# Spreading per-token factors by TensorE's transposing mode, from reciprocals written 64 times each

## The edit

Both turns use `transpose` (TensorE's transposing mode, against the same identity) in place of a plain product. In `spread` the operand and the count stay: four times a column broadcast to 128. In the attentions the operand used to be one head's column broadcast to 64 columns, one product per head; now VectorE's reciprocal reads each head's sum 64 times through a broadcast and writes 64 equal columns, `rden` grows from 8 to 512 columns, and TensorE turns 128 columns, two heads, at once. The similar `q_spread` of the second block is left as it was.

```diff
-        rden = own("rden", [P, 8])
+        rden = own("rden", [P, T])
...
             def spread(vals, col, bank):
                 for blk in range(NQB):
-                    last = nc.tensor.matmul(ps[bank][:, blk * P:(blk + 1) * P],
-                                            vals[:, col + blk:col + blk + 1].to_broadcast([P, P]), ident,
-                                            start=True, stop=True)
+                    last = nc.tensor.transpose(ps[bank][:, blk * P:(blk + 1) * P],
+                                               vals[:, col + blk:col + blk + 1].to_broadcast([P, P]), ident)
...
-                    for hh in range(n_heads):
-                        half = slice(HD * (hh % 2), HD * (hh % 2) + HD)
-                        last = nc.tensor.matmul(ps[r_bank][half, hh // 2 * P:(hh // 2 + 1) * P],
-                                                rden[:, hh:hh + 1].to_broadcast([P, HD]), ident, start=True, stop=True)
+                    for pair in range(n_heads // 2):
+                        two = slice(pair * P, (pair + 1) * P)
+                        last = nc.tensor.transpose(ps[r_bank][:, two], rden[:, two], ident)
                     last.then_inc(r_done, 1)
...
-                        nc.vector.reciprocal(rden[:, 0:n_heads], den[:, last // n_heads % 2, 0:n_heads]).then_inc(rden_ready, 1)
+                        each = den[:, last // n_heads % 2, 0:n_heads].unsqueeze(2).to_broadcast([P, n_heads, HD])
+                        nc.vector.reciprocal(rden[:, 0:width].rearrange("p (h e) -> p h e", e=HD), each).then_inc(rden_ready, 1)
```

## What the kernel has to compute

```python
y_a = mla_mixer(...)            # 8 heads, all 512 keys:  softmax(q k^T) v
y_b = dilated_mixer(...)        # 4 heads, three dilations joined:  e / den, then sum over groups
y_c = neighbourhood_mixer(...)  # 8 heads
x = x + merged(y_a, y_b, y_c) @ w_o[l]
h = rms_norm(x, g_ffn[l])       # x * rsqrt(mean(x*x) + eps) * g, one factor per token
x = x + (silu(h @ w1[l]) * (h @ w3[l])) @ w2[l]
```

## The kernel as it stood

| | |
|---|---|
| Median of three runs | 2486.15 us |
| Runs | 2490.54, 2486.11, 2486.15 us |
| Span of the profiled execution | 2489.7 us |
| Own time of the profiled execution | 2490.54 us |
| TensorE busy (PE) | 2449.2 us, 98% |
| TensorE weight load (PEld) | 1980.2 us, 80% |
| GpSimd busy (POOL) | 1821.6 us, 73% |
| VectorE busy (DVE) | 1070.7 us, 43% |
| ScalarE busy (ACT) | 683.6 us, 27% |
| Mean granted TensorE clock | 0.991 |

### One profiled run, no edit

How to read it: one execution, slowest core, us unless ns; L and a number is a source line. 1 busy time by engine, 2 the same in 40 slices (tenths; PEclk the granted TensorE clock), 3 DMA queues, 4 the chain that set the end, 5 groups by cost and what they waited for, 6 DMA issues and landing times.

```text
span 2489.7 us, 38364 instructions
## 1 busy us (share of the span) xinstructions
PE 2449.2 (98%) x12667; PEld 1980.2 (80%) x12667; DVE 1070.7 (43%) x1715; ACT 683.6 (27%) x1330; POOL 1821.6 (73%) x2371
## 2 busy tenths in 40 slices
PE   9999999999999999999999999999999999999998
PEld 7776777888888888877687888888888887778876
DVE  5657453224222224547735222421213717572475
ACT  4445223112201003526415111210102414323251
POOL 6688667778777778768866777787878666657654
PEclk9999999999999999999999999999999999989999
DMA  4333312333323323333421323332322222112211
GB/s 147 93 111 116 139 60 73 99 92 94 99 94 95 99 93 95 96 98 111 162 76 45 98 92 95 93 101 93 99 95 88 86 85 77 31 48 86 84 35 68
DMA packets 65525, 226.58 MB, mean 91 GB/s; under 512 B 7552, under 2 KB 14208, under 8 KB 64896
## 3 DMA queue, kind: packets, MB, share of 16 engines
q1 hardware_dynamic: 63824, 221.19, 28.1%
q10 hardware_dynamic: 1584, 3.86, 0.5%
HBM read 222.93 MB, written 2.10 MB: 90 GB/s over the span
## 4 chain that ended last, share of the span: by engine, by line
PE 43%; POOL 29%; issue 21%; DMA 2%; POOLq 2%; ACT 1%; DVE 1%; SPq 0%; DVEq 0%; ACTq 0%
PE ps L641 12%; PE ps L643 11%; PE ps L642 11%; POOL wlo L505 10%; POOL whi L503 8%; POOL raw L531 3%; POOL pool_tick L502 3%; POOL ada_acc L533 3%; DMA raw<-w_abc 2%; POOL prob L547 2%; PE ps L794 1%; PE ps L759 1%; POOLq L504 1%; ACT ps L1524 1%; PE ps L1223 1%
## 5 line engine op out<-in xcount | busy, mean ns | idle before, releaser
L505 POOL TENSOR_TENSOR wlo<-raw,whi 128x512 fp32r<-128x512 f32 (+1 forms) x700 | 937.0, 1339 | 56.0
L641 PE MATMUL ps<-h,whi 128*128 128x512 f32 (+1 forms) x1952 | 769.3, 394 | 6.9 <-POOL wlo L505 3.5
L643 PE MATMUL ps<-h,wlo 128*128 128x512 f32 (+1 forms) x1952 | 762.6, 391 | 0.0
L642 PE MATMUL ps<-h,whi 128*128 128x512 f32 (+1 forms) x1952 | 762.5, 391 | 0.0
L502 POOL TENSOR_TENSOR pool_tick<-one 128x1 f32<-128x1 f32 x700 | 157.6, 225 | 497.2 <-PE ps L643 436.3
L641 PEld LDWEIGHTS ps<-h,whi 128*128 128x128 f32 (+1 forms) x1952 | 367.0, 188 | 86.8 <-issue 6.2
L503 POOL CAST whi<-raw 128x512 fp32r<-128x512 f32 (+1 forms) x700 | 435.9, 623 | 0.0
L643 PEld LDWEIGHTS ps<-h,wlo 128*128 128x128 f32 (+1 forms) x1952 | 366.8, 188 | 78.3
L642 PEld LDWEIGHTS ps<-h,whi 128*128 128x128 f32 (+1 forms) x1952 | 367.2, 188 | 75.5
L641 PE MATMUL ps<-y,whi 128*128 128x512 f32 x608 | 238.4, 392 | 0.2
L643 PE MATMUL ps<-y,wlo 128*128 128x512 f32 x608 | 236.9, 390 | 0.0
(11 more groups left out here) (330 smaller groups left out, 3270.9 us busy)
## 6 DMA issues: line engine op xcount, KB each, us to landing
raw<-w SPq DMA_DIRECT2D x120, 512.0 KB, 3.5
raw<-w_abc SPq DMA_DIRECT2D x68, 512.0 KB, 3.5
raw<-w_ada SPq DMA_DIRECT2D x48, 512.0 KB, 3.5
raw<-w_gate SPq DMA_DIRECT2D x48, 512.0 KB, 3.5
raw<-w_in SPq DMA_DIRECT2D x44, 512.0 KB, 3.5
raw<-w_pac SPq DMA_DIRECT2D x16, 512.0 KB, 3.6
raw<-w_o SPq DMA_DIRECT2D x16, 512.0 KB, 3.5
raw<-w_out SPq DMA_DIRECT2D x16, 512.0 KB, 3.5
```

The source lines that it names most:

```text
L505: pool.tensor_tensor(wlo[:, s, r], raw[:, s, r], whi[:, s, r].bitcast(F32), ALU.subtract).then_inc(made, 1)
L641: nc.tensor.matmul(out, whi[:, s, w], moving[:, c, :], start=(c == 0), stop=False)
L642: nc.tensor.matmul(out, whi[:, s, w], rest[:, c, :], start=False, stop=False)
L643: last = nc.tensor.matmul(out, wlo[:, s, w], moving[:, c, :], start=False, stop=(c == n - 1))
```

## Forecast, written ahead of the run

The prediction took TensorE, busy 98% of the span, to bound the kernel. Waits of 24 and 11 us less 12 us of saved TensorE time made about 23 us slower, 2509 us, range 2495 to 2521.

## Timing with the edit

Change in run time: +1.6%.

| | before | after |
|---|---|---|
| Median | 2488.35 us (4 runs) | 2526.7 us (4 runs) |
| Ratio after / before | | 1.0157 (95% interval 1.0145 to 1.0169) |
| Span of the profiled execution | 2489.7 us | 2525.7 us |
| TensorE busy | 2449.2 us | 2451.3 us |
| VectorE busy | 1070.7 us | 1103.2 us |

The change makes the kernel 1.57% slower, some 39 us (0.0157 x 2488 us), with 204 TensorE records fewer (12667 to 12463). The time lies above the forecast range, 2495 to 2521 us.

The account below looks back on a forecast made before the run.

Parts of the forecast that it names:

- wide reciprocals cost 6.4 ns a column: VectorE's reciprocals ahead of the heads' turn: about 6.4 ns a column, so 3.4 us at 512 columns, 1.8 at 256.
- The way to the other side: Wide reciprocals run near 1 ns a column, TensorE hardly waits, much of the saving remains: 2478 us; faster given 0.11.
- TensorE would stand about 3 us in each block of eight heads and most of 1.6 us in each of four: Attentions: TensorE waits for the wide reciprocal, 24 us over 8 eight-head blocks, some 12 less slack over 8 four-head blocks.
- The saving of 12 us: TensorE time removed by transposes: about 6 us at 15 spreads, perhaps 1 at the last, some 6 in 16 attention blocks.
- about 7 were forecast: Spreads: four transposes replace four products, 0.35 to 0.4 us at each of 15, perhaps 1 us more at the last.
- 6 were forecast: Heads' turn: four transposes at about 0.6 us replace sixteen records at 1.09 for eight heads; some 6 us over 16 blocks.
- The sum, 24 + 11 - 12 = 23 us: Whole kernel: eight-head waits plus four-head waits less the TensorE saving, about 23 us slower, 2509 us.
- the lost time would not be regained behind the attentions: Behind the attentions: the stages there keep TensorE full, so the 24 and 11 us of waits stay lost.
- The step that failed: Eight-head attention: TensorE, taking the reciprocal's result at 229.54, would stand until about 232.5, 3 us in 8 blocks, 24 us.

## Afterwards

### Why the prediction was too low

**The main cause, outright.** The change costs 39 us (2488.35 to 2526.7, ratio 1.0157) because VectorE's reciprocal became 64 times as wide right in front of TensorE. It takes 3.35 us instead of 0.20 for eight heads and 1.75 instead of 0.17 for four, and TensorE, which needs it at once, waits 35.1 us in 16 blocks instead of 3.7; behind ten of the waits TensorE's granted clock is at 1.2 instead of 2.4 GHz, which costs some 13 to 15 us more. The spreads give 5 us back. With narrow reciprocals and one product per head put back, and only the norms' spreads changed, the kernel took 2484.81 us (0.9979 of before). With the changed kernel's TensorE program kept and the narrow reciprocals copied wide by ScalarE, it took 2491.48 us (1.0007).

**That wide reciprocals cost 6.4 ns a column** was right. The estimates of 3.4 and 1.8 us, from reciprocals of 4, 8 and 40 columns, were measured as 3.345 and 1.746. The way to the other side, a wide reciprocal at the pace of a copy, did not come.

**That TensorE would stand about 3 us in each block of eight heads and most of 1.6 us in each of four**, 24 and 11 us, was right in kind and slightly high: 2.74 to 2.99 us for eight heads, 1.85 us in three of four blocks of four heads where 0.28 had been waited before, no longer wait in the fourth (0.62 us, 0.99 before), and 35.1 - 3.7 = 31.4 us in all.

**The saving of 12 us** was too large, by about 3 us. The spreads alone gave 5 us by the ratio (0.0021 x 2490, with an interval of 3 to 7.5) where about 7 were forecast, which is no clear miss. The heads' turn, to the first value product, went from 0.93 to 0.59 us for eight heads and from about 0.48 to 0.36 for four, at full clock, so 8 x 0.34 + 8 x 0.12 = 3.7 us where 6 were forecast. A record's duration with the pipeline's tail (1.09 us) had been compared there instead of the distance to the next work.

**The sum, 24 + 11 - 12 = 23 us**, is therefore close to what waits and savings make of it, 31.4 - 5 - 3.7 = 22.7 us, but by luck: both were some 3 us too high, and that cancelled. That the lost time would not be regained behind the attentions was right. The step that failed is the one that took the wait itself for the whole price: "TensorE would stand until about 232.5, 3 us in each of 8 blocks, 24 us". It let TensorE go on afterwards at the pace of the rows before, so it put the slower work behind the wait at nothing; that term measured about 15 us. In the trace, TensorE busy 1.11 of 3.90 us was followed by a granted clock of 0.50 to 0.64, and the same 17 records of a value product took 2.18 us instead of 1.15. A block of eight heads lengthened by 4.11 us, not by 2.9 less the saving.

This was tested by putting products that nothing reads into the wait, with the reciprocals left as wide and as late. Filled for eight heads alone, the distances from block to block there shortened by 1.37 to 1.65 us, and the granted clock of that attention went from 0.93 to 1.00. Filled in both attentions, the clock stayed at 1.00 in both and the kernel took 2516.98 us (1.0106), 12.7 us less than the change by the ratios.

The traces close the sum. From the first reciprocal of the four-head attention to the last multiplication of the eight-head one the kernel took 113.2 us in layer one and 113.3 in layer two before, and 135.6 and 135.5 after: 44.5 us more. Less the 5 us that the spreads gave, this is the 39 measured. Of the 44.5 the low clock made about 15: 12.4 in the eight-head attentions, which went from 66 to 59.8 us each with the waits filled, and 3 in the two blocks of four heads that went on slowly (3.38 and 3.31 us from their turn to the next transposes, against 1.82 in the blocks just before them). The remaining 29 are the waits less the shorter turns, 31.4 - 3.7 = 27.7 us, to within 2 us.

The Trainium skill, "TensorE: Matmul & The Clock Gate", Part 1, "What's actually happening", puts it so: the default state is throttled, and activity releases the throttle. The runs agree: granted clock 0.50 behind the waits, 1.00 once they were filled. That the clock can fall in this kernel stood on the page before: one of its 40 slices, the 36th, has the granted clock at 0.8.

### What to carry to other kernels

A wait on the engine that bounds the kernel can have two prices, its length and the pace of the work behind it; where TensorE ran full before, look up its granted clock wherever it already idles, and add that to the sum. Widening an operation so that another engine needs fewer instructions pays only if the operation is cheap by the column: do the dear one (here a reciprocal at 6.2 ns a column) narrow, and spread its result with the cheapest engine that is free. Here even that only brought back the time of before (1.0007); the gain (0.9979) came from leaving the heads' turn as it was. Count what a shortened run of TensorE records gives by the distance from its start to the next work's start, not by durations that include the pipeline's tail.

### What the runs showed of the hardware that was not expected

- A wait of 2.74 to 2.99 us, between stretches of full work, brought TensorE's granted clock from 1.00 to its lower level, 1.2 GHz, for work behind it, in all eight blocks of the eight-head attention: in some from the turn on (0.50), in others only from the value products on (1.00 for the turn at 274.39 us, 0.54 behind it). Waits of 1.85 to 1.89 us did so in two of six blocks of the four-head attention and not in the others, in the same run and with the same TensorE work around them (value products of 1.53 and 2.83 us). What decides between the two was not tried.
- With only the longer waits filled, the clock was lower behind the shorter ones (0.97 to 0.94 and 0.89), and in that execution more than half of the gain was lost again. In layer one the shorter waits come first, ahead of any filling, so the clock behind an equal wait differs between executions (first wait 1.85 us in both, value products of 1.53 and 1.96 us).
- VectorE's copy between two tiles of SBUF took 0.29 us for 256 columns alone and up to 2.30 us when it started inside an instruction of GpSimd, ending with that instruction. ScalarE's copies of 256 and 512 columns took 0.41 to 0.63 us beside the same instructions. The wide reciprocal itself did not stretch there: 1.74 and 1.75 us for 256 columns wherever it fell.
